# Gated linear attention in a two-layer decoder step: 64x64 score matmuls on alternating row halves, masks on head pairs

**Profile.** How to read it: one execution, slowest core, us unless ns; L and a number is a source line. 1 busy time by engine, 2 the same in 40 slices (tenths; PEclk the granted TensorE clock), 3 DMA queues, 4 the chain that set the end, 5 groups by cost and what they waited for, 6 DMA issues and landing times. The chain is left out here.

```text
span 2017.7 us, 34929 instructions
## 1 busy us (share of the span) xinstructions
PE 1777.5 (88%) x14732; PEld 1690.7 (84%) x14732; DVE 1137.4 (56%) x1652; ACT 462.1 (23%) x645; POOL 859.6 (43%) x622
## 2 busy tenths in 40 slices
PE   6979887638997699999989989999559999998997
PEld 6979866428886699999989979887449999998996
DVE  4777634585553577777642256763626677777112
ACT  4001100341110334333310030102212433333001
POOL 4647682630000364444466656200015544444763
PEclk8999876659996899999999999855669999999998
DMA  4212210102000122222222222411421222222222
GB/s 173 73 62 78 101 42 6 83 0 91 3 3 24 42 86 88 82 79 81 83 68 86 79 79 66 165 15 66 89 71 52 91 83 84 83 83 68 79 82 87
DMA packets 48374, 144.11 MB, mean 71 GB/s; under 512 B 16753, under 2 KB 17921, under 8 KB 46081
## 3 DMA queue, kind: packets, MB, share of 16 engines
q1 hardware_dynamic: 48288, 142.95, 22.7%
HBM read 123.54 MB, written 17.03 MB: 70 GB/s over the span
## 5 line engine op out<-in xcount | busy, mean ns | idle before, releaser
L279 PE MATMUL PP<-arena_r,dual_r 128*128 128x288 f32 (+1 forms) x6428 | 1112.0, 297 | 59.7 <-DVE hT_r L269 15.8
L279 PEld LDWEIGHTS PP<-arena_r,dual_r 128*128 128x128 f32 (+1 forms) x6428 | 963.1, 190 | 63.9 <-issue 33.9
L279 PE MATMUL PP<-hT_r,dual_r 128*128 128x288 f32 (+1 forms) x2176 | 645.5, 297 | 0.0
L266 POOL TENSOR_TENSOR dual_r<-w_ring,dual_r 128x1024 fp32r<-128x1024 f32 (+1 forms) x198 | 484.8, 2449 | 17.9 <-ACT dual_r L1636 4.6
L266 POOL TENSOR_TENSOR dual_r<-w_ring,cst 128x1024 fp32r<-128x1024 f32 (+1 forms) x114 | 215.7, 1892 | 570.6 <-PE PP L279 371.7
L279 PEld LDWEIGHTS PP<-hT_r,dual_r 128*128 128x128 f32 (+1 forms) x2176 | 409.5, 188 | 1.4
L279 PE MATMUL PP<-arena 64*64 64x64 f32 (+8 forms) x3480 | 279.5, 272 | 62.9 <-ACT arena L1729 24.0
L269 DVE SCALAR_TENSOR_TENSOR rowbuf<-rowbuf,convp 128x592 f32<-128x592 f32 x176 | 271.6, 1543 | 91.3 <-ACT rowbuf L1659 90.7
L279 PEld LDWEIGHTS PP<-arena 64*64 64x64 f32 (+3 forms) x3480 | 248.9, 166 | 88.1 <-ACT arena L1729 25.6
L266 DVE TENSOR_TENSOR xT<-PP,xT 128x576 f32<-128x576 f32 x32 | 24.3, 758 | 258.7 <-PE PP L279 258.7
L1636 ACT ACTIVATE dual_r<-w_ring 128x1024 fp32r<-128x1024 f32 x84 | 89.2, 1062 | 329.1 <-PE PP L279 329.1
(11 more groups left out here) (252 smaller groups left out, 1518.0 us busy)
## 6 DMA issues: line engine op xcount, KB each, us to landing
w_ring<-in_w SPq DMA_DIRECT2D x150, 512.0 KB, 3.4
w_ring<-in_w_down SPq DMA_DIRECT2D x32, 448.0 KB, 3.3
w_ring<-in_w_down SPq DMA_DIRECT2D x16, 512.0 KB, 3.5
xT<-in_x SPq DMA_DIRECT2D x4, 576.0 KB, 6.3
gy_scratch<-dual SPq DMA_DIRECT2D x1, 2304.0 KB, 12.5
dual<-gy_scratch SPq DMA_DIRECT2D x1, 2304.0 KB, 13.3
out_y<-hT SPq DMA_DIRECT2D x4, 576.0 KB
hT<-in_C SPq DMA_DIRECT2D x1, 2064.0 KB, 8.9
```

Of the source, the lines that this page charges most:

```text
L266: return eng.tensor_tensor(out, a, b, op)
L279: return nc.tensor.matmul(out, lhsT, rhs, start=start, stop=stop)
```

**Starting point.**

| | us |
|---|---|
| median of 3 runs | 2016.71 (2014.39 to 2019.61) |
| profiled execution | 2019.52 |
| its span in the trace | 2017.7 |
| TensorE busy | 1777.5 (88%) |
| VectorE busy | 1137.4 (56%) |
| GpSimd busy | 859.6 (43%) |
| ScalarE busy | 462.1 (23%) |

**Task.**

```python
def step(S, xs):                       # over chunks; b batch, h head
    qc, kc, vc, lc = xs
    bc = jnp.cumsum(lc, axis=2)        # lc: log decay of each key channel
    inter = jnp.einsum('bhtd,bhdv->bhtv', qc * jnp.exp(bc), S)
    diff = jnp.where(causal, bc[:, :, :, None, :] - bc[:, :, None, :, :], -jnp.inf)
    att = jnp.einsum('bhtd,bhsd,bhtsd->bhts', qc, kc, jnp.exp(diff))
    o = inter + jnp.einsum('bhts,bhsv->bhtv', att, vc)
    bl = bc[:, :, -1]
    S = jnp.exp(bl)[..., None] * S + jnp.einsum('bhsd,bhsv->bhdv', kc * jnp.exp(bl[:, :, None] - bc), vc)
    return S, o
```

**Change tried.** It rewrites the GLA loop on TensorE, ScalarE and VectorE, and nothing else.

- *Levels as 64x64 matmuls.* Levels 1 to 6 and the diagonal lie in the two 64x64 squares of a chunk's diagonal; they are computed as such, two squares j for each of seven levels, and level 0 as one 64x64 product. A pair t of heads has 28 + 2 matmuls of 64 columns, with the row half a innermost, so that consecutive matmuls alternate between the heads. They go to `PP[t]`: bank a, partition half j, column 64e.
- *Masks on pairs, sums by additions.* VectorE multiplies both heads' seven levels with one mask of 64 columns a level (128 partitions, 896 elements), copies level 0 from PSUM, and sums the levels with additions instead of a reduction. The lower left quarter of `attg` is set to zero once ahead of the loop.
- *Order.* Scores of chunk c + 1 are computed ahead of the outputs of chunk c, one pair ahead of each output. `vt`, `kgt` and `Sg` have two buffers.
- *Samples.* The sample outputs alternate between the two heads of a pair at each of the eight states. `Vm` folds the eight sequences to four (`seqh`), with the contraction of the sample state in two row quarters of 32.

```diff
-GLEV = 8
+GLEV = 7
-    put("gla", np.concatenate(lev, 1))
-    put("gla_s", np.concatenate([m[:64, :64] for m in lev[4:]], 1))
+    put("gla", np.concatenate([np.concatenate([m[:64, :64], m[64:, 64:]], 0) for m in lev[1:]], 1))
+    put("seqh", (s2 % 32 // 8 == np.arange(4)[None]) * 1.0)
...
-        vt = at(25408, 4, 128)
-        kgt = at(25920, 2, 128)
-        Sg = at(26176, 2, 128)
+        vt = [at(25408, 4, 128), at(26432, 4, 128)]
+        kgt = [at(25920, 2, 128), at(26944, 2, 128)]
+        Sg = [at(26176, 2, 128), at(27200, 2, 128)]
...
+            def gla_scores(c, t):
+
+                n, c0 = chunk(c)
+                if c:
+                    pe.wait_ge(S("gl_am"), 2 * (c - 1) + t + 1)
+                for e, v in enumerate(range(1, 8) if c < NCH else range(4, 8)):
+                    for j in range(n // 64):
+                        cols = slice(c0 + 64 * j, c0 + 64 * j + 64)
+                        for a in range(2):
+                            r = slice(64 * a, 64 * a + 64)
+                            lhs, rhs = ((XL[r, t, v, cols], XL[r, t, v, cols]) if v < 7
+                                        else (zo[r, 2 + t, cols], zo[r, t, cols]))
+                            last = mm(PP[t][64 * j:64 * j + 64, a, 64 * e:64 * e + 64], lhs, rhs)
+                if c < NCH:
+                    for a in range(2):
+                        r = slice(64 * a, 64 * a + 64)
+                        last = mm(PP[t][0:64, a, 448:512], XL[r, t, 0, c0:c0 + 64], XL[r, t, 0, c0 + 64:c0 + 128])
+                last.then_inc(S("gl_sc"), 1)
...
+            def gla_out(c, t):
...
+                pe.wait_ge(S("gl_at"), 2 * c + t + 1)
+                out = [bank(6 + a)[:, t * n:(t + 1) * n] for a in range(2)]
+                if c < NCH:
+                    for a in range(2):
+                        r = slice(64 * a, 64 * a + 64)
+                        mm(out[a], vt[(c + 1) % 2][:, 2 * t + a, :], attg[:, 2 * t + a, :], True, False)
+                        last = mm(out[a], Sg[c % 2][r, t, :], QG[r, t, cols], False, True)
+                else:
+                    for a in range(2):
+                        mm(out[a], vt[(c + 1) % 2][:, 2 * t + a, :], attg[:, 2 * t + a, 0:n], True, False)
+                    for j in range(8):
+                        for a in range(2):
+                            r = slice(64 * a, 64 * a + 64)
+                            last = mm(out[a][:, 8 * j:8 * j + 8], SSg[r, t, j, :], QG[r, t, c0 + 8 * j:c0 + 8 * j + 8],
                                       False, j == 7)
                 last.then_inc(S("gl_o"), 1)
...
+            gla_tok(0)
+            gla_scores(0, 0)
+            gla_scores(0, 1)
+            for c in range(NCH):
+                gla_state(c)
+                gla_scores(c + 1, 0)
+                gla_out(c, 0)
+                gla_tok(c + 1)
+                gla_scores(c + 1, 1)
+                gla_out(c, 1)
+            gla_out(NCH, 0)
+            gla_out(NCH, 1)
...
+                    for a in range(2):
+                        q = slice(32 * a, 32 * a + 32)
+                        last = mm(PP[t][r, a, :], kgt[(NCH + 1) % 2][q, t, r], Vm[q, h])
...
-                    V.tensor_reduce(attg[0:n, h, 0:n], w.rearrange("p (v n) -> p n v", v=nl), AX.X,
-                                    ALU.add).then_inc(S("gl_at"), 1)
...
+                    chain(tt(V, w.rearrange("p a v n -> p a (v n)"), PP[t][:, :, 0:GLEV * 64],
+                             bc(c_("gla", GLEV * 64), 1, 2), ALU.mult))
+                    if c:
+                        dve.wait_ge(S("gl_o"), 2 * (c - 1) + t + 1)
+                    V.tensor_copy(attg[0:64, hs, 64:P], PP[t][0:64, :, GLEV * 64:512]).then_inc(S("gl_am"), 1)
+                    chain(tt(V, w[:, :, 0:3], w[:, :, 0:3], w[:, :, 3:6], ALU.add))
+                    chain(tt(V, w[:, :, 0:3:2], w[:, :, 0:3:2], w[:, :, 1:7:5], ALU.add))
+                    tt(V, attg[0:64, hs, 0:64], w[0:64, :, 0], w[0:64, :, 2], ALU.add)
+                    tt(V, attg[64:P, hs, 64:P], w[64:P, :, 0], w[64:P, :, 2], ALU.add).then_inc(S("gl_at"), 1)
```

More of the change, by code:

```diff
@@ L482, in odd_sp @@
             sp.wait_ge(S("gl_st"), NCH + 1)
-            out("pG", Sg)
+            out("pG", Sg[NCH % 2])
             sp.wait_ge(S("gs_st"), 2)
@@ L635, in odd_pe, with chunk, gla_tok @@
             all_free(pe, "o_in", O_TILES)
-            for c in range(NCH + 1):
-                n, c0 = (L, L * c) if c < NCH else (NSAMP, SEQ)
+            def chunk(c):
+                return (L, L * c) if c < NCH else (NSAMP, SEQ)
+            def gla_tok(c):
+                n, c0 = chunk(c)
                 cols = slice(c0, c0 + n)
@@ L647, in odd_pe, with gla_state @@
+            def gla_state(c):
+                pe.wait_ge(S("gl_tokc"), c + 1)
+                pe.wait_ge(S("gl_st"), c + 1)
                 for h in range(GH):
                     t, r = h // 2, slice(64 * (h % 2), 64 * (h % 2) + 64)
[L649 to L670, removed]
-                    else:
-                        for j in range(8):
-                            last = mm(out[:, 8 * j:8 * j + 8], SSg[r, t, j, :], QG[r, t, c0 + 8 * j:c0 + 8 * j + 8],
+                    last = mm(bank(5)[r, 256 + t * P:256 + (t + 1) * P], kgt[(c + 1) % 2][:, t, r],
+                              vt[(c + 1) % 2][:, h, :])
@@ new lines, in odd_pe @@
+            gla_scores(0, 0)
[9 more added lines that the diff above has]
+            gla_out(NCH, 1)
+            pe.wait_ge(S("o_rows"), 4)
+            pe.wait_ge(S("gl_am"), 2 * NCH + 2)
+            for t in range(2):
+                for h in (2 * t, 2 * t + 1):
+                    r = slice(64 * (h % 2), 64 * (h % 2) + 64)
+                    for a in range(2):
+                        q = slice(32 * a, 32 * a + 32)
+                        last = mm(PP[t][r, a, :], kgt[(NCH + 1) % 2][q, t, r], Vm[q, h])
+                last.then_inc(S("gs_s"), 1)
@@ L890, in odd_dve @@
             dve.wait_ge(S("proj_done"), USE["o_in"] + O_TILES)
-            V.memset(Sg, 0.0).then_inc(S("gl_st"), 1)
+            V.memset(Sg[0], 0.0).then_inc(S("gl_st"), 1)
+            V.memset(attg[64:P, :, 0:64], 0.0)
             all_free(dve, "o_in", O_TILES)
@@ new lines, in odd_dve @@
+            for c in range(NCH):
+                gla_mask(c, 0)
+                dve.wait_ge(S("gl_s"), c + 1)
+                if c:
+                    dve.wait_ge(S("gl_o"), 2 * c)
+                for t in range(2):
+                    last = stt(Sg[(c + 1) % 2][:, t, :], Sg[c % 2][:, t, :], ebl[:, t, c:c + 1],
+                               bank(5)[:, 256 + t * P:256 + (t + 1) * P], ALU.mult, ALU.add)
+                last.then_inc(S("gl_st"), 1)
+                dve.wait_ge(S("gl_st"), c + 2)
+                gla_mask(c, 1)
```

91 lines of the change are left out of this document (44 added, 47 removed).

**After the run.** The edit saved 3.1% of the run time.

The changed kernel takes 1955.72 us (median of 4 runs, 1952.66 to 1960.43) against 2018.16 us beside it on the same chip: ratio 0.9685, 95% interval 0.9659 to 0.9712. The forecast was 1956.2. The total came out as forecast; two steps under it did not, and their errors cancelled in part. One execution each of two later kernels, in a slower state of the chip, is left out of all medians and ratios.

The account below looks back on a forecast made before the run. TensorE at half clock was taken as the bound, VectorE close behind. Terms 4.5 + 3 x 8.6 + 6.1 + 1.0 + 9.3 + 3.6 = 50.4 us against 110.9 gave 1956.2 us, range 1947 to 1981.

Parts of the forecast that it names:

- ahead of the passes: Before the first pass of the GLA loop: transposes and two score blocks at full clock, 4.5 us.
- three passes: First three GLA loop passes, each with state, two score blocks, two pairs' outputs and transposes: 8.6 us each at full clock.
- wait for ScalarE: After the fourth pass: sample outputs wait for ScalarE's copies of the last outputs, 1.0 us.
- sample outputs: After the passes: two heads alternate, 4.7 us a pair, 9.3 us in all, kept at half clock.
- sample state: End of the GLA loop: four row and column quarters go together, 3.6 us, or 7.1 if not.
- Score block: In the passes: 60 records, two quadrants at a time, 1.75 us at full clock, 1.95 with the shape change.
- second rival: Score blocks: all four quadrants at once at full clock, blocks 0.87 + 0.2 us, total 1949 us; chance 0.10.
- No wait on TensorE: In the passes: VectorE's 6.4 us of work fits in TensorE's 8.6 us pass, so TensorE never waits.
- The clock: In the passes: TensorE stays at granted 1.00, as in RWKV, with both row halves working and no wait.
- first rival: In the passes: the clock falls to 0.50 all the same, a pass 16.2 us, total taken as 1980 us; chance 0.22.
- No overlap: Score blocks: row halves don't overlap with these quadrants, a block 6.4 + 0.3 us, total 2016 us; chance 0.06.
- slower rival: Score blocks: each turn to another quadrant costs 0.3 us, a block 15.4 us, total 2105 us; chance 0.04.

Follow-up runs that it names:

- column halves only: Changed kernel with the row half outermost in a score block, so records alternate between column halves: 1960.83 us, ratio 0.9762 to the kernel before.
- row halves only: Changed kernel with the token square outermost in a score block, so records alternate between row halves: 1956.09 us, ratio 0.9699 to the kernel before.
- regrouped version: Changed kernel with a pair's outputs regrouped, both value products first, then both state products; run twice: 1951.03 and 1950.94 us.
- changed again: The changed kernel once more, unaltered, profiled a second time: 1959.05 us, ratio 0.9701 to the kernel before, stretch 48.1 us.
- samples undone: Changed kernel with sample outputs one head after the other and the sample state contracted over all 64 rows: 1966.05 us, ratio 0.9765 to the kernel before.
- level 0 on ScalarE: Changed kernel with level 0 copied from PSUM by ScalarE instead of VectorE: 1967.42 us, ratio 0.9741 to the kernel before.
- three together: Changed kernel with level 0 copied by ScalarE, outputs regrouped, and VectorE's four S5 row copies on GpSimd: 1957.32 us, ratio 0.9696 to the kernel before.
- the last of the table: Changed kernel with outputs regrouped, S5 row copies and level 0 on ScalarE, level 0's second copy behind the output copies: 1953.30 us, ratio 0.9678 to before.
- regrouped with the S5 rows on ScalarE: Changed kernel with outputs regrouped and VectorE's four S5 row copies moved to ScalarE: 1953.31 us, ratio 0.9673 to the kernel before.
- blocks one by one: Changed kernel with score blocks ordered head, token square, level, so one quadrant works at a time: 1965.63 us, ratio 0.9748 to the kernel before.

**Why the prediction was right, and where it was not.**

| term | predicted, us | measured, us |
|---|---|---|
| ahead of the passes | 4.5 | 2.79 |
| three passes | 25.9 (8.62 each) | 8.44 + 8.30 + 6.88 = 23.62 |
| fourth pass | 6.1 | 6.10 |
| wait for ScalarE | 1.0 | 0.75 |
| sample outputs | 9.3 | 8.66 |
| sample state | 3.6 | 3.62 |
| sum | 50.4 | 45.5 (48.1 in the second profile) |

*Score block: mis-sized.* 1.75 us for two quadrants at a time was the step that failed. It is 0.93 us, 1.08 with the change of shape (1.95 predicted): the rate of the second rival. The argument against it, that two column halves share a row half's streams, is refuted by both the changed kernel and the run with column halves only. The Trainium skill, TensorEngine Tiling (Array Packing), section Overview, has four independent 64x64 tiles; the trace agrees, 0.0146 us a record on four against 0.029 on two. The rows of RWKV gave the right price for two quadrants, 0.029 here too; what failed was to price four by it. Even with row halves only a block took 1.46 us instead of 1.75, as the two token squares overlap at the turn.

*"No wait on TensorE": failed.* With short blocks TensorE needs 6.88 us a pass and VectorE 6.6, and VectorE starts late. I had counted its work in a pass and not what stands ahead of its first mask: 2.5 us of copies. The first pass took 8.44 us, 1.44 of it waiting for VectorE. So the block's 0.87 us, twice a pass, would have given 5.2 us in three passes and gave 2.2; in the second pass the hole took most of what was lost. The regrouped version shows the bound bare: TensorE is busy 5.9 us a pass there, and VectorE's updates are 6.6 apart.

*Why the total agreed all the same.* The stretch gained 65.4 us in the first profile and 62.9 in the second, where 60.5 was forecast. The 1.4 us lost behind the loop come off that, and the second execution lost 3.0 us ahead of the sample products, where the clock fell. Medians give 62.4, and 59.9 when the kernel was run again. That the median came within 0.5 us of 1956.2 is luck: medians of the kernel before lie 5 us apart in this study, and the number is closer than its steps were: a rate twice as good as assumed, paid back by VectorE, a hole in the instruction stream and a clock that does not always hold. The second rival's 1949 us missed for the same three.

*The clock: right in the first profile, for a reason that fell.* In no profile did it fall in a pass where TensorE had not stood idle: not with two halves, not with one quadrant. It fell within passes, each time behind a wait or a hole, in five versions of the new order (changed again, samples undone, level 0 on ScalarE, three together, the last of the table) and without that order. But it held in others with idle times as long (changed; regrouped twice; regrouped with the S5 rows on ScalarE), so idle time is what goes ahead of a fall and does not settle it. Where the clock was up when the sample outputs began, it fell within them, 0.6 to 2.7 us after their wait for ScalarE; that decides how much of their first pair runs at full clock. What settles it stays open. The first rival is thus not refuted: it came true in part, in some executions.

*What held.* VectorE's steps: 1.09, 0.28, and 1.62 us for the four additions, 2.99 a pair with the gaps (2.9 predicted). Outputs: 0.417 us a product at full clock, 1.67 a pair. State 0.59, transposes 0.80. The sample outputs at half clock, the sample state with four tiles at once. The S5 rounds did not wait for loads; TensorE's wait for one after them is 15.8 us, and was 16.7. No overlap and the slower rival were refuted by the records.

*What each part is worth*, from undoing it: the order 25 to 28 us, the samples 9, the alternation of score records 7 to 10, of which two quadrants give all but the 1.5 us above. These overlap through the clock and don't add up.

**What to carry to other kernels.**

When a change speeds up two engines that feed each other, write down each one's work per pass and also where in the pass each starts; the slower start sets the first passes. Past that point a faster engine only waits, and waits can cost the clock, so look for relief on the engine that the other one waits for at that point: grouping products by tile shape gained 4 us and more (in part by the clock), where four quadrants instead of two had gained nothing that the total shows. Work moved to an idle engine goes into that engine's queue: look at what then stands behind it.

**What the runs showed of the hardware.**

*Holes between instruction packets.* I had not expected TensorE to stop with no wait at all. The hole in the changed kernel lies behind record 49 of the third chunk's first block, and so it does in the regrouped version; there a second follows 126 records later. Between the two lie 256 instructions: 126 matmuls, 127 weight loads and 3 on semaphores. Instruction packets on the DMA queues carry 16 KB (0.95 MB in 58), and one begins 2.2 to 2.5 us ahead of the end of each hole: in the changed kernel between 1296.0 and 1296.2 (resumed 1298.51), in the regrouped one between 1295.6 and 1295.8, and 1301.8 and 1302.0 (resumed 1298.13 and 1304.14). All 14 such holes in the loops of this study, in eight profiles, end 2.2 to 2.5 us after the start of a packet. The changed kernel's page (packets, MB, share), and its DMA view of 1296.0 to 1296.2:

```profile
q8 instruction: 58, 0.95, 0.2%
```

```profile
q8 instruction: 1, 0.02, 30.3%
```

The Trainium skill, Advanced Engine Details and Errata, section ISA Cache, has cache lines of 16 KB, 256 instructions; the size of the packets and the distance of the holes agree. How many lines TensorE keeps, no run here shows. With blocks one by one there was no hole. That packets are late because TensorE runs through them faster is the reading that fits; no run changed the instructions alone to show it.

*GpSimd beside VectorE.* VectorE's additions from SBUF took 2.81 us instead of 1.64 while GpSimd copied; its product from PSUM kept its 1.09. GpSimd lost as well: its fourth copy, beside the additions, took 1.58 us, the three before 1.24 to 1.26. The Trainium skill, SBUF — State Buffer, section Who interferes with whom, has a VectorE instruction with two SBUF inputs contending with a GpSimd one that reads SBUF; the rows agree.

*Change of tile shape at full clock.* Alternating 128-row and 64-row products take 0.417 us a product (two records), 0.2 more than two alike; grouped by shape a pair needs 1.07 instead of 1.67 us. Not all of that is the changes: grouped, the two 64-row products lie on different row halves and start 0.007 us apart, so they also overlap. No run separates the two.
